# MLP first products: order of the 512-column and 256-column streams within a contraction tile

### What does this kernel compute?

```python
def sqrelu_mlp(h, w1, w2):              # layers 0 and 1, D_FF = 4096
    return jnp.square(jax.nn.relu(h @ w1)) @ w2
...
gu = xn @ w_ffn_in[l]                   # layers 2 and 3
g_ff, u_ff = gu[..., :D_FF_2], gu[..., D_FF_2:]
h = h + (jax.nn.silu(g_ff) * u_ff) @ w_ffn_out[l]
```

### What does the change do?

In wide blocks, all contraction tiles but the last now have the four streams of 512 columns of the four feature tiles first, and then the four of 256 columns. In the last tile the four of 256 columns come first, and then the four of 512, each of which closes its bank. Streams, operands and sums are the same; the blocks that are not wide keep their order.

```diff
--- before.py
+++ after.py
@@ -307,29 +307,35 @@
             def by_feature(names, banks, srcs, wide, behind=None):
 
 
+
                 outs = [fill(n, b) for n, b in zip(names, banks)]
+                at = lambda f: slice(f * P, (f + 1) * P)
                 for i, src in enumerate(srcs):
                     g, hi, lo, w = unit(src, 2)
                     for j in range(2):
                         k = 2 * i + j
                         both = XT2[:, k, :, :].rearrange("p s t -> p (s t)")
+                        begun = 1 if j == 0 and g else None
+                        if not wide:
+                            for f, name in enumerate(names):
+                                m = products(outs[f][:, 0:T], hi[:, j, at(f)], lo[:, j, at(f)], XT[0][:, k, :],
+                                             XT[1][:, k, :], k == 0, k == KT - 1, begun if f == 0 else None)
+                                if k == KT - 1:
+                                    close(name, m)
+                            continue
+                        if k == KT - 1:
+                            for f in range(len(names)):
+                                pe.matmul(outs[f][:, 0:T], lo[:, j, at(f)], XT[0][:, k, :], start=False, stop=False)
                         for f, name in enumerate(names):
-                            at = slice(f * P, (f + 1) * P)
-                            begun = 1 if j == 0 and f == 0 and g else None
-                            if not wide:
-                                m = products(outs[f][:, 0:T], hi[:, j, at], lo[:, j, at], XT[0][:, k, :], XT[1][:, k, :],
-                                             k == 0, k == KT - 1, begun)
-                            elif k < KT - 1:
-                                m = pe.matmul(outs[f][:, :], hi[:, j, at], both, start=(k == 0), stop=False)
-                                if begun is not None:
-                                    m.then_inc(unit_used, begun)
-                                    state["used"] += 1
-                                pe.matmul(outs[f][:, 0:T], lo[:, j, at], XT[0][:, k, :], start=False, stop=False)
-                            else:
-                                pe.matmul(outs[f][:, 0:T], lo[:, j, at], XT[0][:, k, :], start=False, stop=False)
-                                m = pe.matmul(outs[f][:, :], hi[:, j, at], both, start=False, stop=True)
+                            m = pe.matmul(outs[f][:, :], hi[:, j, at(f)], both, start=(k == 0), stop=(k == KT - 1))
+                            if begun is not None and f == 0:
+                                m.then_inc(unit_used, begun)
+                                state["used"] += 1
                             if k == KT - 1:
                                 close(name, m)
+                        if k < KT - 1:
+                            for f in range(len(names)):
+                                pe.matmul(outs[f][:, 0:T], lo[:, j, at(f)], XT[0][:, k, :], start=False, stop=False)
                     if behind and i in behind:
                         behind[i]()
 
```

### What did one profiled run look like?

The page is one execution under the profiler, slowest core; times in us unless marked ns, Lnnn a source line. Parts: engine busy times, 40 slices in busy tenths (PEclk is TensorE's granted clock), DMA queues, the critical chain, the costliest instruction groups (busy, mean ns, idle before and its releaser), DMA issues.

```text
span 1366.8 us, 18745 instructions
## 1 busy us (share of the span) xinstructions
PE 1326.5 (97%) x7309; PEld 1132.7 (83%) x7309; DVE 869.9 (64%) x1154; ACT 716.1 (52%) x1177; POOL 122.1 (9%) x158
## 2 busy tenths in 40 slices
PE   6879999999999999999999999999999999999998
PEld 5868888887888888888988778888889887788887
DVE  4775656657645666567775666666676755666665
ACT  5565544546565545446554455555565444555553
POOL 2101100004201200003101020000021000100000
PEclk9999999999999999999999999999999998999999
DMA  9433655455423555545632145555356211555551
GB/s 363 165 123 122 232 186 197 172 186 201 170 80 121 200 199 186 186 172 192 206 111 76 48 170 186 193 187 196 136 199 218 93 63 62 172 190 189 189 186 46
DMA packets 62327, 224.43 MB, mean 164 GB/s; under 512 B 7192, under 2 KB 7328, under 8 KB 62240
## 3 DMA queue, kind: packets, MB, share of 16 engines
q1 hardware_dynamic: 59616, 214.23, 45.3%
q0 software_dynamic: 1904, 6.82, 1.5%
q10 hardware_dynamic: 720, 2.19, 0.4%
HBM read 222.16 MB, written 1.05 MB: 163 GB/s over the span
## 4 chain that ended last, share of the span: by engine, by line
PE 83%; DVE 9%; ACT 3%; POOL 2%; issue 2%; DMA 0%; ACTq 0%; POOLq 0%; DVEq 0%
PE ps L277 16%; PE ps L323 15%; PE ps L282 15%; PE ps L281 15%; PE ps L327 8%; PE ps L433 3%; PE ps L468 2%; DVE wlo L1538 2%; PE ps L330 2%; PE ps L491 2%; PE ps L797 2%; PE ps L329 1%; DVE xn L1577 1%; ACT xn L1020 1%; PE ps L472 1%
## 5 line engine op out<-in xcount | busy, mean ns | idle before, releaser
L1538 DVE TENSOR_TENSOR wlo<-raw,whi 128x1024 fp32r<-128x1024 f32 (+1 forms) x402 | 479.5, 1212 | 270.2 <-ACT whi L983 268.4
L983 ACT ACTIVATE whi<-raw 128x1024 fp32r<-128x1024 f32 (+1 forms) x409 | 424.1, 1048 | 289.7 <-PE ps L323 178.9
L323 PE MATMUL ps<-XT,whi 128*128 128x512 f32 x896 | 318.6, 399 | 0.0
L327 PE MATMUL ps<-XT,wlo 128*128 128x256 f32 x896 | 251.5, 281 | 0.0
L323 PEld LDWEIGHTS ps<-XT,whi 128*128 128x128 f32 x896 | 168.4, 188 | 41.1
L277 PE MATMUL ps<-whi,HT_hi 128*128 128x512 f32 (+1 forms) x496 | 187.5, 378 | 1.5 <-DVE wlo L1538 1.0
L282 PE MATMUL ps<-whi,HT_lo 128*128 128x512 f32 (+1 forms) x496 | 186.3, 376 | 0.0
L281 PE MATMUL ps<-wlo,HT_hi 128*128 128x512 f32 (+1 forms) x496 | 186.2, 375 | 0.0
L327 PEld LDWEIGHTS ps<-XT,wlo 128*128 128x128 f32 x896 | 169.3, 189 | 1.2
L277 PE MATMUL ps<-whi,XT 128*128 128x512 f32 (+1 forms) x304 | 122.5, 403 | 6.9 <-DVE wlo L1538 4.6
L282 PE MATMUL ps<-whi,XT 128*128 128x512 f32 (+1 forms) x304 | 118.0, 388 | 0.0
(11 more groups left out here) (254 smaller groups left out, 1845.1 us busy)
## 6 DMA issues: line engine op xcount, KB each, us to landing
raw<-in_w_m SPq DMA_DIRECT2D x152, 512.0 KB, 4.2
raw<-in_w_n SPq DMA_DIRECT2D x108, 512.0 KB, 4.2
raw<-in_w_c SPq DMA_DIRECT2D x48, 512.0 KB, 3.8
raw<-in_w_o SPq DMA_DIRECT2D x32, 512.0 KB, 3.5
raw<-in_w_kv SPq DMA_DIRECT2D x16, 512.0 KB, 4.5
raw<-in_w_b SPq DMA_DIRECT2D x16, 512.0 KB, 4.2
raw<-in_w_w SPq DMA_DIRECT2D x16, 512.0 KB, 5.5
raw<-in_w_a SPq DMA_DIRECT2D x12, 512.0 KB, 8.8
```

The source lines that it names most:

```text
L323: m = pe.matmul(outs[f][:, :], hi[:, j, at], both, start=(k == 0), stop=False)
L327: pe.matmul(outs[f][:, 0:T], lo[:, j, at], XT[0][:, k, :], start=False, stop=False)
L983: act.activation(whi[:, g % NSPLIT, 0:w], raw[:, g % NRAW, 0:w], ACT.Copy).then_inc(split_hi, 1)
L1538: dve.tensor_tensor(wlo[:, g % NSPLIT, 0:w], raw[:, g % NRAW, 0:w], whi[:, g % NSPLIT, 0:w].bitcast(F32), ALU.subtract).then_inc(split_lo, 1)
```

### How fast was the old version?

| | |
|---|---|
| median of 3 runs (lowest to highest) | 1368.66 us (1366.49 to 1369.4) |
| profiled execution, its time and span | 1368.92 us, 1366.8 us |
| TensorE matmul busy | 1326.5 us, 97% of the span |
| weight loads, VectorE, ScalarE busy | 83%, 64%, 52% of the span |
| granted TensorE clock, mean | 0.988 |
| chain that ended last | TensorE 83%, VectorE 9%, ScalarE 3% |
| of that chain L323, L327, L330, L329 | 15%, 8%, 2%, 1% |

### What was predicted before the run?

TensorE was taken to bound the first products through the distance between stream starts. Of 6.1 us extra for alternating widths, about three quarters, 4.6 us, comes off and nothing else moves: 1364.1 us, range 1360.5 to 1368.9.

### Did it help?

About level: a run takes 0.22% less time than it did.

The kernel after takes 1365.03 us (median, 1360.5 to 1368.53) against 1367.68 us for the kernel before in the same series: ratio 0.9978, interval 0.9970 to 0.9987, which is 3.0 us of 1367.68 (1.8 to 4.1). It is faster, by less than the 4.6 us forecast.

What follows compares the result with a forecast made beforehand.

Steps and rivals of the forecast that it cites:

- What bounds the stretch: First products: TensorE shows no idle time before 512-column streams, so distance between starts counts, wholly on the path setting the end.
- Size of the extra: Wide blocks: an alternating pair costs 0.006 us more than two unmixed streams, 6.1 us over 1024 pairs.
- Cause of the extra, width and not the operands: Wide blocks: the pair's extra, 6.1 us in all, comes from alternating 512-column and 256-column streams.
- way to no change: Wide blocks: the pair's extra belongs to these operands, not the alternation; time stays near 1368.5 us; chance 0.33 within 0.2%.
- Three quarters of the extra removed: Wide blocks: one width change each direction per four pairs, where there were four, so 4.6 us of 6.1 comes off.
- The way to a slower kernel: First bank's 0.36 us delay reaches TensorE after each of 32 wide blocks: 11.5 us, giving 1375.6 us; chance 0.07 slower.

### Why was the prediction right, and which term was too large?

The measured cause: TensorE is never idle ahead of the streams of the wide blocks, and the spacing of its stream starts fell. Mixing the two widths makes a 512-column stream cost more than the 226.7 ns that it costs among its like, and a 256-column stream a little less than its 120.0 ns. With widths alternating the means were 235.8 and 117.0 ns; with runs of four they are 231.6 and 118.6 ns. So a pair, one stream of each width, went from 352.8 to 350.2 ns. Over the 2048 streams of the wide blocks that is 2.65 us (361.9 to 359.3), and the kernel is 3.0 us faster (1.8 to 4.1).

- **What bounds the stretch: right.** The forecast was that the distance between stream starts counts, that no stream is removed, and that all of it lies on the path. The wide blocks gave back 2.65 us and the kernel 3.0 us; the other streams of the program moved by only 1.0 us, 994.5 to 993.5.
- **Size of the extra: right.** It was put at 6 ns a pair over unmixed streams. Measured, a pair cost 352.8 ns where a 512 and a 256 among their like cost 226.7 + 120.0 = 346.7 ns. The 1024 pairs are right too, though the 128 of the last tile are a seventh of the other 896 and not an eighth.
- **Cause of the extra, width and not the operands: right, and shown.** The forecast's way to no change was that the extra belongs to the operands. With all streams at 512 columns, in the old order and with the same weights, the starts were 226.8 ns apart. With the widths alternating but neighbours in different PSUM banks, the time stayed (ratio 0.9997, 0.9988 to 1.0006).
- **Three quarters of the extra removed: too large.** The forecast took each change of width to cost the same on the spot, so that a quarter of the changes would leave a quarter of the extra: 4.6 us of 6.1 gone. The changes of width did fall, from 1984 to 448, but the extra of a pair only from 6.1 to 3.5 ns, and the wide blocks gave back 2.65 us. The price is not paid on the spot: behind 256-column streams the next five of 512 columns are late by 6, 9, 1, 6 and 4 ns, together some 27 ns, and the first two of 256 columns behind 512s are early by 7 ns together. A run of four behind 256-column streams pays 22 of the 27 ns; four alternating streams paid 37 ns. With eight streams of 512 columns in a row and then eight of 256, the sixth to eighth were at 226.7 ns, the blocks fell to 357.7 us and the kernel took 1362.65 us against 1368.32 us.
- **The time: close, in part by luck.** The forecast of 1364.1 us came within 1 us of the measured 1365.03 us because it started from 1368.66 us, while the kernel before took 1367.68 us when the two were compared. That hides 1.0 us of the gain that is missing.
- **The way to a slower kernel: the delay came, its effect did not.** The fear was that the first bank of a block, closing some 0.36 us later, would hold up TensorE after each of 32 blocks. The first bank did close later: ScalarE's idle time ahead of it went from 12.6 to 24.1 us, 0.36 us a block. TensorE was not held up by it: there is no idle time ahead of the streams of the wide blocks, and 1.6 us, where it was 1.5 us, ahead of the streams that use the activations.

The price does not simply fall with the number of switches. Two streams of 512 columns and then their two of 256, with about twice as many switches as the change, had the shortest wide blocks, 357.4 us in one run: the 512-column streams cost 232.8 ns there, 1.2 ns more than in runs of four, but every 256-column stream was an early one (115.6 ns in the mean, 3.0 ns less). Why a stream is late or early by these amounts stays open: the records show when streams start, not what in TensorE holds them.

### What carries over to other kernels?

When an engine is never idle, its time can still move with the order of its instructions: take the distance from start to start in each order that the trace already holds, and compare it with that of streams among their like. Look also at how many streams it takes to settle after a change; a price that is spread over the next five is saved only in part by runs of four. Such orders are best tried as runs of two, four and eight, as the result here was not in the order of the run length.

### What was not expected of the hardware?

- The width of a stream acts on streams up to five later: in the kernel before and in that with runs of eight, 512-column streams behind 256s started about 233, 236, 228, 233, 231 and then 226.7 ns apart, whether the next were of the same block or of the second products.
- With a weight load for each stream, 256 columns cost 120.0 ns and 512 columns 226.7 ns among their like. The duration of a load, 0.19 us, is longer than the 120.0 ns and so is not its price. The timeline of TensorE's weight loads in the kernel before, where 256-column streams follow each other:

```profile
967.71 0.19 PEld L281 LDWEIGHTS ps<-XT,whi 128*128 128x128 f32 x1
967.82 0.19 PEld L282 LDWEIGHTS ps<-XT,wlo 128*128 128x128 f32 x1
967.94 0.19 PEld L277 LDWEIGHTS ps<-XT,whi 128*128 128x128 f32 x1
```

  Each lasts 0.19 us, and the next starts 0.11 to 0.12 us after it.
- The time of the runs of one kernel follows the granted clock, if not in every pair of runs: among the 20 of the kernel after, the two at a mean of 0.988 took 1368.27 and 1368.53 us, the four at 0.992 between 1360.5 and 1363.07 us. That scatter is larger than the gain, which shows only over many runs or in the sums of starts. The Trainium skill, "TensorE: Matmul & The Clock Gate", section "What's actually happening", has 1.2 and 2.4 GHz as the clock's levels. In the profiles before and after, the granted clock was 1.00, the upper one, at every stream of the wide blocks, so the clock is not the cause of the gain there.
